# A long convolution on five engines: filter sums, bias and evacuation rearranged, GpSimd's share given to VectorE

### What does this kernel compute?

```
filt = (hdn @ f_w3).reshape(L, 2, 2, D) * exp(-t * deltas)      # order, direction, channel
kern = concat(h_fwd, 0, h_bwd reversed)                         # both directions
conv(u) = irfft(rfft(u, 2L) * rfft(kern), 2L)[:L] + u * bias
u = x1 * conv_0(v);  u = x2 * conv_1(u);  out = u @ w_out
```

### What was edited?

- Features: both directions of `f_w3` are loaded on both halves of the rows; GpSimd (four instructions instead of two) leaves the sum on rows 0 to 63 and the difference on rows 64 to 127. The bias row and a unit row are laid down; `hx` holds the first tap for both halves.
- FL: a pair of matmuls takes rows 0 to 63 for the sum and rows 64 to 127 for the difference, into two banks. The first tap (FL0, P1) takes two matmuls over 128 rows and one of a single row, which adds the bias.
- Order of jobs: FL0 FL1 T0 T1 FL2 FL3 P1 U.. P2 H.. I0 I1 P3 (before: P1 first, P3 ahead of I0).
- VectorE: spectrum, product and back of both f, then both responses whole, then the context product; GpSimd has nothing left in `stage_hyena`. Copies by ScalarE are whole bank pairs.
- Gates: one instruction for each of I0 and I1, reading PSUM in token order and writing contiguously; no bias there.

```diff
             def filt(x, j):
+                a, b = claim(f"{x}FL{j}")
+                for n, t in enumerate((2 * j, 2 * j + 1)):
+                    to = slice(n * Q, (n + 1) * Q)
+                    if t:
+                        pe.matmul(a[:, to], hd[half(0), every4(t)], ws[half(0), o, c], start=True, stop=True)
+                        last = pe.matmul(b[:, to], hd[half(1), every4(t)], ws[half(1), o, c], start=True, stop=True)
+                    else:
+                        first_taps(x, a[:, to], b[:, to], 0)
+            def first_taps(x, s, d, n):
+                pe.matmul(d, hx[:, n + 1, :], ws[:, o, c], start=True, stop=True)
+                pe.matmul(s, hx[:, n, :], ws[:, o, c], start=True, stop=False)
+                return pe.matmul(s, unit[64 * o:64 * o + 1, :], biasr[64 * o:64 * o + 1, c],
+                                 start=False, stop=True)
...
+                    act.wait_ge(dve_s.sem, dve_s.at(f"{x - 1}h{f}"))
+                act.activation(hl[f][:, 2:4, :], k.psum[:, 1024 * p:1024 * p + 1024].rearrange("p (c n) -> p c n", c=2), ACT.Copy)
...
+                act.wait_ge(dve_s.sem, dve_s.at(f"{x}u0"))
                 act.activation(pk, k.psum[:, 1024 * p:1024 * p + 1024].rearrange("p (c n) -> p c n", c=4), ACT.Copy)
...
             def responses(x, f):
+                tt(hs[f][:, 0, :], near, far, ALU.add)
+                tt(hs[f][:, 1, :], near, far, ALU.subtract)
+                dve.drain()
+                tt(resp[f][:, 0:5:4, :], two(hs[f][:, 0, :]), two(odd), ALU.add)
+                tt(resp[f][:, 2:7:4, :], two(hs[f][:, 0, :]), two(odd), ALU.subtract)
+                tt(resp[f][:, 3:6:2, :], two(hs[f][:, 1, :]), two(turned), ALU.add)
+                tt(resp[f][:, 1:8:6, :], two(hs[f][:, 1, :]), two(turned), ALU.subtract)
...
+                for f in range(2):
+                    spectrum(x, f)
+                    product(x, f)
+                    back(x, f)
                 if nxt:
+                    for f in range(2):
+                        responses(nxt, f)
+                tt(ptmp[0], pk[:, 0:2, :], rows(2), ALU.mult)
...
+                for m in range(QT):
+                    dve.wait_ge(pe_s.sem, pe_s.at(f"{x}I{m}"))
+                    by_token = g[:, m, NP_:T].rearrange("p (b r) -> p b r", r=4)
+                    tt(by_token, k.psum[:, 1024 * p:1024 * p + 1024].rearrange("p (r b) -> p b r", r=4), by_token, ALU.mult)
+                tt(g[:, :, 0:NP_], a[:, 0:Q].rearrange("p (m n) -> p m n", m=2), g[:, :, 0:NP_], ALU.mult)
```

More of the change, by code:

```diff
@@ L1962, in stage_hyena @@
     two = lambda t: t.rearrange("p (c n) -> p c n", c=2)
-    hl = k.tiles(HL0, 4, 512)
+    hl = [k.tiles(HL0 + 2048 * f, 4, 512) for f in range(2)]
+    hs = [k.tiles(AB0 + 1024 * f, 2, 512) for f in range(2)]
     resp = [k.tiles(RH0 + 2048 * f, 8, Q) for f in range(2)]
@@ L1986, in filter_marks, with response_marks @@
         dve_n.append(f"{x}w{j}")
+    def response_marks(x):
+        for f in range(2):
+            jobs.extend([f"{x}H{f}B", f"{x}H{f}A"])
+            act_n.extend([f"{x}H{f}B", f"{x}H{f}A"])
     for j in range(4):
         filter_marks(0, j)
[L1990 to L1994, removed]
+    response_marks(0)
+    dve_n.extend(["0h0", "0h1"])
     for x in range(N):
         nxt = x + 1 if x + 1 < N else None
+        for j in range(2 if nxt else 0):
+            filter_marks(nxt, j)
+        jobs.extend([f"{x}T0", f"{x}T1"])
+        act_n.extend([f"{x}T0", f"{x}T1"])
+        for j in range(2, 4 if nxt else 2):
+            filter_marks(nxt, j)
         jobs.append(f"{x}P1")
@@ L2088, in filt @@
                 o, c = x % 2, chans(x // 2)
[L2089 to L2096, removed]
-                last.then_inc(pe_s.sem, 1)
+                a, b = claim(f"{x}FL{j}")
[6 more added lines that the diff above has]
+                        first_taps(x, a[:, to], b[:, to], 0)
+                last.then_inc(pe_s.sem, 1)
+            def first_taps(x, s, d, n):
+                o, c = x % 2, chans(x // 2)
+                pe.matmul(d, hx[:, n + 1, :], ws[:, o, c], start=True, stop=True)
+                pe.matmul(s, hx[:, n, :], ws[:, o, c], start=True, stop=False)
+                return pe.matmul(s, unit[64 * o:64 * o + 1, :], biasr[64 * o:64 * o + 1, c],
+                                 start=False, stop=True)
             def transform(to, terms):
@@ L2131, in _ @@
                 u, nxt = source(x), x + 1 if x + 1 < N else None
[L2132 to L2142, removed]
                 if nxt:
@@ L2175, in _ @@
                         respond(nxt, f)
[L2176 to L2182, removed]
                 pe.wait_ge(dve_s.sem, dve_s.at(f"{x}z1"))
@@ L2190, in _ @@
                                                  it[:, c, r, f, :], start=(n == 0), stop=(n == 3))
-                        last.then_inc(pe_s.sem, 1)
+                    last.then_inc(pe_s.sem, 1)
+                a, _ = claim(f"{x}P3")
+                pe.wait_ge(dve_s.sem, dve_s.at(f"{x}pa"))
+                for m in range(QT):
+                    for c in range(2):
+                        last = pe.matmul(a[:, m * 128:(m + 1) * 128], pa[:, c, m * 128:(m + 1) * 128], ptab[:, 2 + c, :],
+                                         start=(c == 0), stop=(c == 1))
+                last.then_inc(pe_s.sem, 1)
         @block.scalar
@@ L2219, in _ @@
                 nxt = x + 1 if x + 1 < N else None
[L2220 to L2224, removed]
                 if nxt:
@@ L2287, in windows @@
                 dve.wait_ge(act_s.sem, act_s.at(f"{x}win{j}"))
-                for n, bank in enumerate(banks(f"{x}FL{j}")):
-                    last = tt(sd[:, :, 2 * j + n, :], two(bank), win[j % 2][:, n:n + 1, :].broadcast_to([128, 2, Q]), ALU.mult)
+                for d, bank in enumerate(banks(f"{x}FL{j}")):
+                    last = tt(sd[:, d, 2 * j:2 * j + 2, :], two(bank), win[j % 2], ALU.mult)
                 last.then_inc(dve_s.sem, 1)
             def responses(x, f):
-                a, _ = banks(f"{x}H{f}A")
                 dve.wait_ge(act_s.sem, act_s.at(f"{x}H{f}A"))
-                if (x, f) != (0, 0):
-                    dve.wait_ge(pool_s.sem, pool_s.at(f"{x}l0" if f else f"{x - 1}l1"))
-                tt(hl[:, 0, :], a, och, ALU.add)
-                tt(hl[:, 2, :], a, och, ALU.subtract).then_inc(dve_s.sem, 1)
+                near, odd, far, turned = (hl[f][:, n, :] for n in range(4))
+                tt(hs[f][:, 0, :], near, far, ALU.add)
+                tt(hs[f][:, 1, :], near, far, ALU.subtract)
+                dve.drain()
+                tt(resp[f][:, 0:5:4, :], two(hs[f][:, 0, :]), two(odd), ALU.add)
+                tt(resp[f][:, 2:7:4, :], two(hs[f][:, 0, :]), two(odd), ALU.subtract)
+                tt(resp[f][:, 3:6:2, :], two(hs[f][:, 1, :]), two(turned), ALU.add)
+                tt(resp[f][:, 1:8:6, :], two(hs[f][:, 1, :]), two(turned), ALU.subtract).then_inc(dve_s.sem, 1)
             def spectrum(x, f):
@@ L2347, in _ @@
                 i, o = divmod(x, 2)
-                u, g, nxt = source(x), gate(x), x + 1 if x + 1 < N else None
-                bias = lambda m: k.col("hbias", 8 * o + i * QT + m)
+                g, nxt = gate(x), x + 1 if x + 1 < N else None
+                if nxt:
+                    for j in range(4):
+                        windows(nxt, j)
                 a, b = banks(f"{x}P1")
@@ L2352, in _ @@
                 tt(psd, two(b), pwin.rearrange("p (o n) -> p o n", o=1).broadcast_to([128, 2, Q]), ALU.mult).then_inc(dve_s.sem, 1)
+                for f in range(2):
+                    spectrum(x, f)
+                    product(x, f)
+                    back(x, f)
                 if nxt:
-                    for j in range(4):
-                        windows(nxt, j)
-                spectrum(x, 0)
-                product(x, 0)
-                if nxt:
-                    responses(nxt, 0)
-                back(x, 0)
-                spectrum(x, 1)
-                product(x, 1)
-                if nxt:
-                    responses(nxt, 1)
-                back(x, 1)
-                a, _ = banks(f"{x}P3")
-                ti = tmp[:, 2048:2048 + 2 * NP_].rearrange("p (m n) -> p m n", m=2)
+                    for f in range(2):
+                        responses(nxt, f)
+                rows = lambda n: pk[:, n:n + 1, :].broadcast_to([128, 2, Q])
                 dve.drain()
-                dve.wait_ge(pe_s.sem, pe_s.at(f"{x}P3"))
-                for m in range(QT):
-                    dve.scalar_tensor_tensor(out=ti[:, m, :], in0=u[:, m, 0:NP_], scalar=bias(m), in1=a[:, m * 128:(m + 1) * 128],
-                                             op0=ALU.mult, op1=ALU.add)
+                dve.wait_ge(act_s.sem, act_s.at(f"{x}pk"))
+                tt(ptmp[0], pk[:, 0:2, :], rows(2), ALU.mult)
+                tt(ptmp[1], pk[:, 1::-1, :], rows(3), ALU.mult)
                 dve.drain()
+                tt(pa[:, 0, :], ptmp[0][:, 0, :], ptmp[1][:, 0, :], ALU.subtract)
```

(17 more changed lines are left out.)

146 lines of the change are left out of this document (60 added, 86 removed).

### What does the profiler show before the change?

The page is one execution under the profiler, slowest core; times in us unless marked ns, Lnnn a source line. Parts: engine busy times, 40 slices in busy tenths (PEclk is TensorE's granted clock), DMA queues, the critical chain, the costliest instruction groups (busy, mean ns, idle before and its releaser), DMA issues. The chain is left out here.

```text
span 5614.9 us, 72727 instructions
## 1 busy us (share of the span) xinstructions
PE 4748.8 (85%) x30112; PEld 3497.2 (62%) x30112; DVE 2472.5 (44%) x3567; ACT 880.9 (16%) x1548; POOL 466.8 (8%) x400
## 2 busy tenths in 40 slices
PE   5999799827888758999989899687777689999897
PEld 3655488716778735777755555376666457777554
DVE  6573577675776633222200133456666332222002
ACT  2000266622222202000000200011111020000001
POOL 0000100000000001112100000022222011111000
PEclk7999899958999979999999999788888899999998
DMA  4453100010000011111021122200000211110210
GB/s 155 147 178 114 32 7 5 12 54 6 0 0 0 3 52 60 41 41 37 30 75 31 52 71 71 89 33 26 34 9 26 98 64 37 37 37 31 74 41 34
DMA packets 220360, 272.99 MB, mean 49 GB/s; under 512 B 17472, under 2 KB 175529, under 8 KB 219082
## 3 DMA queue, kind: packets, MB, share of 16 engines
q1 hardware_dynamic: 206538, 207.39, 11.5%
q10 hardware_dynamic: 13408, 54.41, 2.4%
q0 software_dynamic: 288, 9.44, 0.4%
HBM read 216.56 MB, written 51.51 MB: 48 GB/s over the span
## 5 line engine op out<-in xcount | busy, mean ns | idle before, releaser
L443 PE MATMUL acc<-arena 128*128 128x384 f32 x5088 | 1665.3, 490 | 120.1 <-DMA arena<-in_ffn_w 41.6
L443 PEld LDWEIGHTS acc<-arena 128*128 128x128 f32 x5088 | 973.8, 192 | 799.5 <-issue 139.4
L640 PE MATMUL acc<-arena 128*128 128x288 f32 x4928 | 1204.9, 408 | 38.4 <-ACT arena L336 24.5
L640 PEld LDWEIGHTS acc<-arena 128*128 128x128 f32 x4928 | 941.2, 191 | 302.5 <-issue 38.3
L545 DVE SCALAR_TENSOR_TENSOR arena<-acc,arena 128x128 f32<-128x128 f32 (+3 forms) x96 | 47.5, 515 | 820.3 <-PE acc L443 820.3
L2104 PE MATMUL acc<-arena 128*128 128x256 f32 x1280 | 296.0, 394 | 95.1 <-DVE arena L2307 92.5
L2104 PEld LDWEIGHTS acc<-arena 128*128 128x128 f32 x1280 | 252.2, 198 | 136.7 <-DVE arena L2307 95.3
L1466 PE MATMUL acc<-arena 64*64 64x128 f32 (+1 forms) x3456 | 187.7, 248 | 71.4 <-DVE arena L1668 40.8
L272 DVE SCALAR_TENSOR_TENSOR arena<-arena 128x512 f32<-128x512 f32 x336 | 237.6, 748 | 13.7 <-issue 0.5
L1076 DVE TENSOR_REDUCE arena<-acc 128x1 f32<-128x1280 f32 (+1 forms) x144 | 195.5, 1358 | 101.8 <-PE acc L1002 94.6
L323 ACT ACTIVATE arena<-arena 128x1152 f32<-128x1152 f32 x40 | 46.0, 1161 | 1203.8 <-PEq L400 728.2
(11 more groups left out here) (308 smaller groups left out, 5512.9 us busy)
## 6 DMA issues: line engine op xcount, KB each, us to landing
arena<-in_ffn_w SPq DMA_DIRECT2D x44, 1024.0 KB, 5.3
arena<-in_ada_w SPq DMA_DIRECT2D x20, 2048.0 KB, 10.2
arena<-in_ffn_w SPq DMA_DIRECT2D x16, 1408.0 KB, 7.1
scratch_z_d<-arena ACTq DMA_DIRECT2D x24, 576.0 KB, 2.8
arena<-scratch_z_d SPq DMA_DIRECT2D x12, 1152.0 KB, 6.9
arena<-in_hy_w_in SPq DMA_DIRECT2D x24, 512.0 KB, 3.7
arena<-in_ab_w_in SPq DMA_DIRECT2D x22, 512.0 KB, 4.2
scratch_x_d<-arena POOLq DMA_DIRECT2D x2, 4608.0 KB, 17.8
```

The lines of the kernel that those rows point to most:

```text
L443: last = pe.matmul(k.bank(tc, TC), slab[j][:, kt, :], src(kt)[:, tc * TC:(tc + 1) * TC], start=(kt == 0), stop=(kt == n_k - 1))
L640: last = pe.matmul(acc(w, m)[:, s, :], left[:, kt, :], right[:, kt, s * TS:(s + 1) * TS], start=(kt == 0), stop=(kt == 3))
```

### How long did it take before?

| | us |
|---|---|
| median of 3 runs (5624.23 to 5628.31) | 5625.49 |
| the profiled execution | 5616.66 |
| its span, first to last instruction | 5614.9 |
| PE busy in the span | 4748.8 (85%) |
| PEld | 3497.2 (62%) |
| DVE | 2472.5 (44%) |
| ACT | 880.9 (16%) |
| POOL | 466.8 (8%) |
| steps of the convolution: from 3647.5 to the last gate | 4399.2 |

### What was predicted before the run?

No engine is full; a chain crossing engines sets the time. Steps 159.5 us less, head 9, tail 2.2, features 1 more: 170 less, predicted 5455 us, range 5425 to 5487 (65%).

### Faster or slower?

The edit saved 3.3% of the run time.

The changed kernel takes 5442.9 us (median of 4 runs, 5436.6 to 5452.4); the kernel before took 5626.9 in the same session. The ratio is 0.967 (95%: 0.966 to 0.969), 184 us less; the forecast was 170 less, 5455. The profiled execution took 5436.63, its span 5434.8, which is 180.1 less than before.

A forecast was written before the change was run, and what follows sets the result against it.

The forecast's parts named there:

- VectorE's chain: Convolution step: without GpSimd and with responses behind the spectrum, each half costs 17.16 us; last product at 34.3 instead of 55.6.
- The waits behind it: TensorE: accumulator wait shrinks from 13.2 to 0.6 us, last-product wait from 10.05 to 4.1; inverse stays at 16.1, lower clock.
- Rival A: The clock holds through TensorE's 4.1 us wait for the last product: 7 x 2.0 less, 5441 us; chance 12%.
- Filter sums: TensorE between inverse and next spectrum: 2.6 us before the transposes, 1.7 behind, prompt's stage 1.65, changes of rows 2.0.
- Rival B: The filter's half-row matmul pairs run one after the other: 3.0 a step and 6 in the head, 5482 us; chance 9%.
- Step length: One convolution step takes 68.9 us against 91.0; the last, without filter sums, 63.8.
- The gate: VectorE's token-order PSUM read takes 2.1 us, between 1.21 and 4.4, and at 2.1 costs the step nothing.
- rival C: VectorE's two token-order gates cost far more, deciding from 4 us each; at 8 us 6 a step, 5503; chance 6%.
- D: The order does not free accumulators as read; part of the 13.2 us wait stays, half the gain lost: 5540; chance 5%.
- F: The chain is shortened, but something outside it sets the step, so no change; chance 1%.
- E: Slower than before: two gate reads eat the step's whole 22 us, needing 16 us each; at 20 us 5690; chance 2%.
- Features: Doubled w3 load, four GpSimd sums for two, slower VectorE beside them, twelve small copies for six: 1 us more (-1 to 4).

### Why was the prediction right, step by step?

- **VectorE's chain**: predicted halves of 17.16 and the last product at 34.3; measured 17.04 and 34.2. Both causes, the order and GpSimd's silence, were right. That the order is the larger one is shown by doing it alone (127) and undoing it (143); the forecast had not divided them.
- **The waits behind it**: 0.6 and 4.1 predicted, 0.48 and 4.13 measured, and the inverse cold: 16.1 predicted, 15.6 to 16.7 measured. Rival A (the clock holds) did not come, and filling the gap shows what it would have been worth: 14 us, as it was priced.
- **Filter sums**: mis-sized both ways. A pair takes 0.47 (two passes, 0.23 apart), not 0.43; the one-row matmul takes 0.62, not 0.43; the changes between whole and half rows were priced 2.0 apart from this. Together 3.29 + 2.17 + 1.96 for filter sums 0 and 1, filter sums 2 and 3 and the prompt's stage make 7.4, where the terms gave 2.6 + 1.7 + 1.65 + 2.0 = 7.95. Rival B did not come: the halves start 10 ns apart. On one half of the rows a pair takes 0.93, and that costs 33 to 41 us; it was priced at 27.
- **Step length**: 68.9 predicted, 67.9 the mean of six, 62.5 the last (63.8). The 1.0 too many is 0.5 in the changes of rows, 0.2 in the correction, the rest spread. Six times 1.0 and 1.3 for the last make 7.4 of the 12 us by which the forecast was high.
- **The gate**: 2.1 taken, 1.22 measured. The nearest row stepped through SBUF, not PSUM, and that was the wrong neighbour: the gate turned round takes 2.02, so the price belongs to the SBUF side. At neither does the time move; rival C did not come. The Trainium skill ("Advanced Engine Details and Errata", PSUM Cachelines) prefers neighbours in PSUM and states a cost of other patterns for matmuls. For VectorE's read at 1 KB steps no run here shows one: 1.22, as in order. The Trainium skill (same page, SBUF Cachelines) names a penalty when each access is in another 16-byte line. The 2.02 agrees.
- **Rivals D and F** did not come: the wait for accumulators is 3.7 us in all, and the step follows the chain. E needed a gate of 16; it took 1.22.
- **Features**: predicted 1 more, measured 1.7 less (from the stage's first matmul to the first filter sum 42.7, before 44.4; 42.7 to 42.8 in every run with the new stage, so it is no scatter). The term that failed is where GpSimd's four sums fall: the doubled load lands later (first sum at 3614.71, before 3609.36), and one VectorE instruction is slowed, line 1934 at 2.73, where two were before (line 1926 at 2.73, line 1928 at 3.33). After, and then before:

```profile
3621.95 2.94 POOL L1901 TENSOR_TENSOR arena<-arena 64x1024 f32<-64x1024 f32 x1
3622.77 2.73 DVE L1934 TENSOR_SCALAR arena<-arena 64x1152 f32<-64x1152 f32 x1
```

```profile
3610.08 2.73 DVE L1926 TENSOR_SCALAR arena<-arena 64x1152 f32<-64x1152 f32 x1
```

- **Head**: 9 predicted, 10.7 measured. The filter sums gave 6.7, as forecast (6.9). What I had not seen is that the granted clock, 0.50 at first, rises inside the first filter sums, at 3653.8, 7.8 us after their start; before it rose at 3667.6, in the responses. A pass on half the rows takes 0.63 until 3653.5 and 0.38 behind it, and the first responses take 20.99 instead of 22.43:

```profile
3653.12 0.63 PE L2098 MATMUL acc<-arena 64*128 64x256 f32 x1
...
3653.87 0.38 PE L2098 MATMUL acc<-arena 64*128 64x256 f32 x1
...
3656.35 20.99 PE L2117 MATMUL acc<-arena 128*128 128x256 f32 x96 [1.64 <-DVE arena L2267]
```

### What carries over to other kernels?

Look first for a wait, on the engine that carries the chain, for something the current step does not use: moving it behind the chain was worth 127 of 184 us here with nothing else changed. Then see what is late next, and put work that is due anyway into that gap rather than accept it: a wait of 4 us cost its own length and 2.2 more in the transform behind it, which ran in part at the lower clock. Where an operation is in no row, ask which of its two sides the nearest row shares.

### What did the runs show of the hardware that was not expected?

- A 128x1024 multiplication that reads PSUM in steps of 1 KB takes 1.22 us, as one that reads it in order does; with SBUF read and written at every fourth element it takes 2.02.
- Matmuls on rows 64 to 127 start beside those on rows 0 to 63 though these stand ahead of them in the program, 10 ns after the first; what reorders them is not shown.
- GpSimd's 128x384 instructions slowed VectorE's instructions with both inputs in SBUF (from 1.22 to as much as 1.85); the one that reads PSUM (line 2300), beside the last of them, took 1.21.
- A matmul of one row between others of 128 and 64 rows holds TensorE longer than one of 128 among its like: 0.62 against 0.43, the changes of rows included.
